# 128-column stationary operands split into two of 64 columns in an RWKV-7 chunk loop

## What was changed

Each matmul of the right-hand sides, of U and of the outputs, whose stationary operand is 128x128, becomes two: one with the first 64 stationary columns, which writes PSUM partitions 0 to 63, one with the other 64, which writes partitions 64 to 127. Both stream the same moving operand. The same is done to the logits and the list. `self.halves` is `(slice(0, 64), slice(64, 128))`.

```diff
--- before.py
+++ after.py
@@ -509,6 +509,7 @@
         self.g2 = a.take(BW)
         self.mu0 = a.take(15)
         self.kac = a.take(4)
+        self.halves = (slice(0, HS), slice(HS, P))
         self.Y = k.Ar.rearrange("p a b -> p (a b)").rearrange("p (a b) -> p a b", a=LCH)
         at = a.at
 
@@ -895,12 +896,14 @@
             if i == 0:
                 pe.wait_ge(k.sem("blocks_kept"), 4 * (g + 1))
             for j in range(HT):
-                pe.matmul(k.bank[d][:, j * P:(j + 1) * P], self.A(d, j, self.chunk(d, i)),
-                          self.S0z[d][:, 2 * j:2 * j + 2, :].rearrange("p a b -> p (a b)"), start=True, stop=False,
-                          skip_group_check=True)
+                for t in self.halves:
+                    pe.matmul(k.bank[d][t, j * P:(j + 1) * P], self.A(d, j, self.chunk(d, i))[:, t],
+                              self.S0z[d][:, 2 * j:2 * j + 2, :].rearrange("p a b -> p (a b)"), start=True, stop=False,
+                              skip_group_check=True)
                 for h in (2 * j, 2 * j + 1):
-                    ins = pe.matmul(k.bank[d][:, h * HS:(h + 1) * HS], self.MK[buf][d][:, self.hh(h), 0, :],
-                                    self.value(d, g, i, h), start=False, stop=True, skip_group_check=True)
+                    for t in self.halves:
+                        ins = pe.matmul(k.bank[d][t, h * HS:(h + 1) * HS], self.MK[buf][d][:, self.hh(h), 0, t],
+                                        self.value(d, g, i, h), start=False, stop=True, skip_group_check=True)
             ins.then_inc(k.sem("rhs_done"), 1)
         self.lv_d(pe, it)
         if more:
@@ -909,8 +912,9 @@
             pe.wait_ge(k.sem("rhs_copied"), 2 * it + d + 1)
             pe.wait_ge(k.sem("lv_kept"), LV * (it + 1))
             for h in range(GH):
-                ins = pe.matmul(k.bank[d][:, HALF + h * HS:HALF + (h + 1) * HS], self.XT[:, d, self.hh(h), :],
-                                self.rhs[d][:, h * HS:(h + 1) * HS], start=True, stop=True)
+                for t in self.halves:
+                    ins = pe.matmul(k.bank[d][t, HALF + h * HS:HALF + (h + 1) * HS], self.XT[:, d, self.hh(h), t],
+                                    self.rhs[d][:, h * HS:(h + 1) * HS], start=True, stop=True)
             ins.then_inc(k.sem("u_done"), 1)
         if more:
             for d in range(2):
@@ -947,15 +951,18 @@
         pe.wait_ge(k.sem("u_copied"), 2 * it + d + 1)
         pe.wait_ge(k.sem("y_added%d" % d), LCH * g + 1 + i - CCH)
         for j in range(HT):
-            pe.matmul(k.bank[2 + d][:, j * P:(j + 1) * P], self.rho(d, j, self.chunk(d, i)),
-                      self.S0z[d][:, 2 * j:2 * j + 2, :].rearrange("p a b -> p (a b)"), start=True, stop=False,
-                      skip_group_check=True)
+            for t in self.halves:
+                pe.matmul(k.bank[2 + d][t, j * P:(j + 1) * P], self.rho(d, j, self.chunk(d, i))[:, t],
+                          self.S0z[d][:, 2 * j:2 * j + 2, :].rearrange("p a b -> p (a b)"), start=True, stop=False,
+                          skip_group_check=True)
             for h in (2 * j, 2 * j + 1):
                 o = k.bank[2 + d][:, h * HS:(h + 1) * HS]
-                pe.matmul(o, self.L1[buf][d][:, self.hh(h), :], self.U[d][:, h * HS:(h + 1) * HS], start=False, stop=False,
-                          skip_group_check=True)
-                ins = pe.matmul(o, self.MK[buf][d][:, self.hh(h), 1, :], self.value(d, g, i, h), start=False, stop=True,
-                                skip_group_check=True)
+                for t in self.halves:
+                    pe.matmul(o[t], self.L1[buf][d][:, self.hh(h), t], self.U[d][:, h * HS:(h + 1) * HS], start=False,
+                              stop=False, skip_group_check=True)
+                for t in self.halves:
+                    ins = pe.matmul(o[t], self.MK[buf][d][:, self.hh(h), 1, t], self.value(d, g, i, h), start=False, stop=True,
+                                    skip_group_check=True)
         ins.then_inc(k.sem("y_done%d" % d), 1)
 
 
@@ -1966,8 +1973,9 @@
                   skip_group_check=True).then_inc(k.sem("ranked"), 1)
         pe.wait_ge(k.sem("slots_ready"), 1)
         for n in range(2 * LCH):
-            ins = pe.matmul(k.bank[6][:, 0:NPAIR], self.hot_p[:, n, :], self.hot_b[:, n, :], start=(n == 0),
-                            stop=(n == 2 * LCH - 1))
+            for q in (slice(0, HS), slice(HS, P)):
+                ins = pe.matmul(k.bank[6][q, 0:NPAIR], self.hot_p[:, n, q], self.hot_b[:, n, :], start=(n == 0),
+                                stop=(n == 2 * LCH - 1))
         ins.then_inc(k.sem("listed"), 1)
 
     def turn_h2(self, pe, t):
@@ -1987,8 +1995,9 @@
         k = self.k
         pe.wait_ge(k.sem("h2t_copied"), 2 * t + 2)
         for kt in range(KT):
-            ins = pe.matmul(k.bank[6][:, t * NE:(t + 1) * NE], self.H2T[:, kt, t * P:(t + 1) * P], self.wr[:, kt, :],
-                            start=(kt == 0), stop=(kt == KT - 1))
+            for q in (slice(0, HS), slice(HS, P)):
+                ins = pe.matmul(k.bank[6][q, t * NE:(t + 1) * NE], self.H2T[:, kt, t * P:(t + 1) * P][:, q], self.wr[:, kt, :],
+                                start=(kt == 0), stop=(kt == KT - 1))
         if t == LCH - 1:
             ins.then_inc(k.sem("logits"), 1)
 
```

## The computation

```python
def step(S, xs):
    r_t, w_t, k_t, v_t, kk_t, a_t = xs
    sa = jnp.einsum('bhvk,bhk->bhv', S, kk_t)
    S = (S * w_t[:, :, None, :] - sa[..., None] * (kk_t * a_t)[:, :, None, :]
         + v_t[..., None] * k_t[:, :, None, :])
    return S, jnp.einsum('bhvk,bhk->bhv', S, r_t)
```

## Where the time went without the edit

| what | value |
|---|---|
| median of 3 runs | 2059.54 us (2054.4 to 2060.39) |
| profiled execution | 2050.76 us, span 2048.7 us |
| TensorE matmul busy | 1655.4 us (81%), 8635 records |
| TensorE weight load busy | 882.9 us (43%) |
| VectorE / ScalarE busy | 811.8 us / 368.1 us |
| chain that ended last | PE 63%, DMA 15%, DVE 9%, issue 6%, ACT 5% |
| granted clock, chunk loop of g = 0 | 309-325 us 0.50; 325-345 0.74; 345-370 0.59; 370-395 1.00 |
| granted clock, chunk loop of g = 1 | 640-655 us 0.50; 670-685 0.50; 685-695 0.67; 695-705 0.73; 705-772 1.00 |

### Profiler output for the unedited kernel

The page is one execution under the profiler, slowest core; times in us unless marked ns, Lnnn a source line. Parts: engine busy times, 40 slices in busy tenths (PEclk is TensorE's granted clock), DMA queues, the critical chain, the costliest instruction groups (busy, mean ns, idle before and its releaser), DMA issues.

```text
span 2048.7 us, 21362 instructions
## 1 busy us (share of the span) xinstructions
PE 1655.4 (81%) x8635; PEld 882.9 (43%) x8635; DVE 811.8 (40%) x1273; ACT 368.1 (18%) x689; POOL 214.6 (10%) x346
## 2 busy tenths in 40 slices
PE   5997877898886887999959786999487878778783
PEld 2553426764444774544545332448322222222221
DVE  1435672323685236498562353434511101111113
ACT  2003313211232231011554210001100000000001
POOL 0000001110011111396000000100000000000001
PEclk9998886899997798999989987999689999898997
DMA  9122255003133001233202103752479999999995
GB/s 318 52 78 76 83 200 191 2 27 103 44 116 99 1 2 42 63 80 99 67 21 95 62 0 112 236 187 95 184 325 427 429 428 429 428 429 428 428 429 212
DMA packets 148791, 365.03 MB, mean 178 GB/s; under 512 B 5531, under 2 KB 118525, under 8 KB 135277
## 3 DMA queue, kind: packets, MB, share of 16 engines
q1 hardware_dynamic: 135680, 320.26, 41.6%
q0 software_dynamic: 5648, 26.30, 3.4%
q10 hardware_dynamic: 7390, 17.43, 2.2%
HBM read 329.88 MB, written 34.10 MB: 178 GB/s over the span
## 4 chain that ended last, share of the span: by engine, by line
PE 63%; DMA 15%; DVE 9%; issue 6%; ACT 5%; SPq 1%; POOL 0%; POOLq 0%; ACTq 0%; DVEq 0%
PE bank L448 22%; DMA arena<-in_e_w 10%; PE bank L2254 8%; PE bank L1937 5%; PE bank L447 3%; PE bank L1950 3%; PE bank L2268 2%; PE bank L775 2%; DMA mod_rows<-arena 2%; PE bank L912 1%; PE bank L902 1%; DMA arena<-in_w_ada 1%; PE bank L1476 1%; PE bank L1458 1%; DMA arena<-in_ret_proj 1%
## 5 line engine op out<-in xcount | busy, mean ns | idle before, releaser
L448 PE MATMUL bank<-arena 128*128 128x512 f32 x1136 | 522.7, 603 | 20.8 <-issue 15.8
L448 PEld LDWEIGHTS bank<-arena 128*128 128x128 f32 x1136 | 219.6, 194 | 244.5 <-issue 238.0
L2254 PE MATMUL bank<-arena 128*64 128x512 f32 x1088 | 264.3, 645 | 69.5 <-DMA arena<-in_e_w 40.3
L2254 PEld LDWEIGHTS bank<-arena 128*64 128x64 f32 x1088 | 83.1, 148 | 239.9 <-issue 181.7
L2268 PE MATMUL bank<-arena 128*64 128x512 f32 x544 | 130.5, 636 | 17.3 <-DVE arena L2311 11.9
L2308 DVE TENSOR_TENSOR arena<-arena,bank 128x512 f32<-128x512 f32 x17 | 17.4, 1026 | 308.8 <-PE bank L2254 308.8
L1937 PE MATMUL bank<-arena 128*128 128x512 f32 x256 | 111.9, 600 | 16.5 <-DMA arena<-in_ret_proj 16.5
L1224 DVE TENSOR_TENSOR arena<-bank,arena 128x256 f32<-128x256 f32 (+1 forms) x128 | 53.8, 484 | 143.1 <-PE bank L775 142.7
L1710 DVE SCALAR_TENSOR_TENSOR arena<-arena 128x512 f32<-128x512 f32 x90 | 102.8, 1142 | 3.2
L2279 ACT ACT_TABLE_LOAD x17 | 21.8, 1283 | 396.9 <-DVE arena L2316 371.4
L1937 PEld LDWEIGHTS bank<-arena 128*128 128x128 f32 x256 | 49.2, 193 | 80.0 <-issue 79.7
(11 more groups left out here) (404 smaller groups left out, 2068.8 us busy)
## 6 DMA issues: line engine op xcount, KB each, us to landing
arena<-in_e_w SPq DMA_DIRECT2D x102, 2048.0 KB, 19.3
arena<-in_w_ada SPq DMA_DIRECT2D x24, 1024.0 KB, 6.4
arena<-in_w_in SPq DMA_DIRECT2D x21, 1024.0 KB, 5.7
arena<-in_w_in SPq DMA_DIRECT2D x33, 512.0 KB, 5.4
expert_rows<-arena SPq DMA_DIRECT2D x1, 12288.0 KB, 42.2
expert_rows<-arena ACTq DMA_DIRECT2D x17, 512.0 KB, 11.2
gate_tiles<-arena ACTq DMA_DIRECT2D x32, 256.0 KB, 2.0
arena<-gate_tiles SPq DMA_DIRECT2D x8, 1024.0 KB, 8.1
```

Of the source, the lines that this page charges most:

```text
L448: last = pe.matmul(lat[:, 0:LAT], lhs, k.hT[:, kt, CTX:TOK], start=(kt == 0), stop=(kt == KT - 1))
L2254: ins = pe.matmul(bank[2 + w][half(u), :], self.xT[:, kt, half(u)], k.we[name][u][:, kt, :], start=(kt == 0), stop=(kt == KT - 1))
```

## A guess before measuring

TensorE was taken to set the pace where the change acts. Context and latent chunks, 10.5 + 23.5 = 34 us, with 4 us for logits and list made 38 us; less 3 for copies gave 2024 us, range 2010 to 2040 us.

## Measured

The kernel now needs 2.6% less time.

The kernel takes 2003.93 us (median of 4 runs, 2002.62 to 2009.75) where it took 2058.88 us (median of 4, 2054.4 to 2060.39): ratio 0.9744, interval 0.9715 to 0.9774. The medians are 55 us apart (by the ratio 53 us), more than the 35 us that were forecast and outside the stated range. The profiled execution has a span of 2000.7 us against 2048.7 us, so the traces account for 48 us; the other 7 us lie in the spread of the runs.

The account below looks back on a forecast made before the run.

Parts of the forecast that it names:

- That wide stationary operands with 64 moving columns cost more than the same product in two 64-column halves in turn: RWKV loop, full clock: a U record takes 121 ns, a pair of halves 73 ns; U saves 0.8 us per chunk.
- That what goes is the time of wide weight loads: RWKV loop matmuls: extra instructions cost nothing and the time removed is that of wide weight loads.
- The price of the chunks at full clock: RWKV loop: context chunks gain 1.4 us each at full clock, latent ones 2.4 us.
- the first outputs' saving would be cut to 0.3 us: Latent chunks: the first outputs call hides VectorE's masks, so only about 0.3 of its 0.65 us arrives.
- The clock: Loops: three of four context and two of eight latent chunks at half clock, gaining about 3 and 4.5 us each.
- The strongest way to the other side: Latent chunks: shorter bursts lower the granted clock, losing some 50 us, kernel about 2075 us; chance of slower 0.02.
- Logits and list, forecast at 4 us: Router: last logits and list save 1.3 us each, with the earlier logits 4 us, all reaching the end.
- The 3 us taken off for copies that would show up: Deduction of 3 us from the summed gain of 38 us for copies that become visible.

Follow-up runs that it names:

- latent chunks alone: Split in the 8 latent chunk steps only, context chunks, logits and list whole, against the kernel before: 2033.98 us, ratio 0.991.
- U alone: Split in U of the 4 context chunk steps only, all other matmuls whole, against the kernel before: 2055.57 us, ratio 0.9983.

## Looking back

### Why the prediction was wrong

It forecast a gain of 35 us (2024 us, range 2010 to 2040) and the medians came 55 us apart (2058.88 to 2003.93 us). The direction was right and so was most of the price of the matmuls. The step that failed is the clock: the sum took the stretches at half clock as given, and they became half as long. The recurrence runs in two loops of six chunk steps, two over context tokens and four over latent ones. They became 44.4 us shorter (262.0 to 217.6 us); the sum had 34 us for them.

- **That wide stationary operands with 64 moving columns cost more than the same product in two 64-column halves in turn: right.** At full clock U's matmuls went from 121 ns a record (16 in 1.93 us) to 34 ns (32 in 1.08 us), 68 ns a pair where 73 had been read off the state update. The doubled instruction count cost nothing.
- **That what goes is the time of wide weight loads: not so by itself.** With the same halves issued one after the other instead of alternating, which has the same narrow loads, a latent chunk at full clock took 21.08 us, against 20.45 us with whole operands and 17.60 us alternating; the loops took 246.5 us instead of 217.9 and the kernel 2039.04 instead of 2005.36 us. What shortens the work is the two halves in turn. The price had been read off the state update, where the halves do alternate, and so it held.
- **The price of the chunks at full clock: nearly right.** Forecast 2.4 us for a latent chunk, 19 us for eight; measured 23 us, 2.85 us for a middle one (20.45 to 17.60). The right-hand sides save 0.9 us instead of 0.6, since their pairs cost 57 ns (0.23 us for four), the second outputs 0.86 instead of 0.65 us (first to second inverse step, 2.76 to 1.90 us). That the first outputs' saving would be cut to 0.3 us, because VectorE's masks of the next chunk must be ready first, was met: from the scores to the inverse 4.30 us became 4.00, with a new wait of 0.47 us for VectorE. For a context chunk 1.4 us was forecast and 1.5 measured: the right-hand sides went from 2.83 to 1.96 us, the stretch with U from 11.57 to 10.95 us. In sum 24.8 us were forecast and 29 measured.
- **The clock: the step that failed.** The sum left three of four context chunks and two of eight latent ones at half clock and only doubled, about, what the changed matmuls save there, which is worth 34 - 24.8 = 9 us. The clock itself changed. The time at half clock in the two loops fell from 105.1 to 54.0 us, and with it instructions that the change does not touch became faster, the state update (1.98 to 1.15 us) and the scores (2.08 to 1.16 us). That is worth 44.4 - 29 = 15 us, an estimate from the durations at full clock. TensorE's busy time in these stretches would give 21 us, but a part turns into waiting: in the first context chunk the wait for the masks, 1.42 us at half clock, is 2.56 us at full clock with the same U. The clearest number: with only the right-hand sides of the four context chunk steps split, which saves 3.5 us of matmul time at full clock, the kernel gained 20 us (ratio 0.9902), and its loops 23 us.
- **What ends the half-clock stay.** Before, the clock stayed at 0.50 through the first context chunk, 31 us in the first loop and 23 in the second, though from 309 to 325 us TensorE was busy 15.04 of 16 us. With split right-hand sides it rose 7.5 to 10.5 us after the loop's start, 2.1 to 5.1 us after the first of them, in all ten loops of the five profiled kernels that split them there, in either order of the halves. With them whole (before, latent chunks alone, U alone: six loops) it rose 16.9 to 31.1 us after the start. Two groups that don't overlap in sixteen loops are hardly the work of chance. In the later chunks, where the clock falls again, the same holds on one side only: in a chunk with split right-hand sides such a stay lasted 6.8 to 10.2 us (18 stays), in one with whole ones it lasted 6.8 us eight times and 17.1 to 23.9 us five times. So every long stay has whole right-hand sides in it, but whole ones don't always bring a long stay; what in them holds the clock back was not isolated. The Trainium skill, in "TensorE: Matmul & The Clock Gate", Part 1, says that "the default state is throttled, and activity releases the throttle". The trace agrees in that the rises with split right-hand sides came in or right behind a stretch in which TensorE had been busy; but the 15.04 of 16 us at 0.50 were busy too, and no rise came in them.
- **The strongest way to the other side**, shorter bursts that lower the clock in the latent chunks, showed in a small form: one more dip per loop, in the second from 699.2 to 702.6 us, makes one chunk 1.55 us longer than its neighbour (19.15 against 17.60 us). All eight loops with split latent chunks have such a dip, and of eight with whole ones a single one has it. Forecast as a possible loss of 50 us, it cost about 3.
- **Logits and list, forecast at 4 us: 3.4 us in the traces, too little for the medians.** The last logits went from 3.63 to 1.94 us, the list from 3.61 to 1.91 us, and with logits and list left whole and the loops split the profiled span was 3.4 us longer; the medians were 2005.36 against 2003.93 us, within the runs' spread.
- **The 3 us taken off for copies that would show up: nothing came of them.** TensorE's waits for ScalarE's copies in a latent chunk at full clock were 0.96 and 1.57 us before and after. The wait that did appear is for VectorE's masks, and it is in the chunks' terms.

The main cause, then: two halves side by side make the work of the loops about 29 us shorter, and the sooner return to full clock gives about 15 us more, mostly in instructions that the change does not touch. About 4 us of the profiled 48 lie outside the loops. The other 7 us up to the 55 us between the medians are mostly the spread of the kernel before, whose profiled execution (2050.76 us) was 8 us faster than its median (2058.88 us); that part of the miss is none of the prediction's steps.

### What to carry to other kernels

Where an fp32 matmul has a 128-column stationary operand and 64 moving columns, price it from a neighbouring pair of column halves in the same trace, and alternate the halves: in one order the pair cost 68 ns here, in the other 90. When a change touches matmuls in a stretch at half clock, ask whether the stretch will still be at half clock; if it won't, count the saving on every TensorE instruction in it, less the waits for other engines that come to light, and give the forecast a range that holds both. Then look at which other engine the shortened matmuls had been hiding.

### What was not expected of the hardware

- A stretch in which TensorE was busy for 15.04 of 16 us (309 to 325 us, whole operands) stayed at half clock, while split right-hand sides at the same place were followed by full clock within 2.1 to 5.1 us. In later chunks whole ones were too, eight times of thirteen.
- Halves of the same side back to back took 45 ns a record with 64 moving columns, more than alternating (34 ns) but less than the 54 ns that had been expected as their least; the same order made the right-hand sides slower than whole operands (3.24 against 2.83 us).
- With the latent chunks alone split, one execution's two loops of the same code differed by 4.9 us (120.87 and 116.01 us) through the clock alone; a single profile of such a kernel can be 10 us off its median (2023.58 against 2033.98 us).
